# End of an attention mixer reordered: depthwise taps, a group's copy, the first tokens' sum and rows

### What is the reference?

```python
def sparse_attn_conformer_mixer(h, w_in, ..., w_out, cos, sin):
    u = h @ w_in
    q, kc, vc, ks, vs, kw, vw, gt, cf = jnp.split(u, offs, axis=-1)
    gates = jax.nn.sigmoid(gt).reshape(bsz, t, NSA_HEADS, 3)
    o_nsa = native_sparse_attention(heads(q), kvs(kc), ..., gates, ...)
    #   per query: gate0 * o_compressed + gate1 * o_selected + gate2 * o_window
    a, b = jnp.split(cf, 2, axis=-1)
    z = a * jax.nn.sigmoid(b)
    z = causal_dwconv(z, conf_dw) + conf_dw_b          # 31 taps, 512 channels
    z = jax.nn.silu(layer_norm(z, conf_ln_g, conf_ln_b))
    return jnp.concatenate([o_nsa, z], axis=-1) @ w_out
```

### Which lines change?

The 93 taps on VectorE are issued in a new order, given by a table: chunks 0 and 1 in turn, then chunk 2 in turn with one of the others, so that nearly no tap follows one of its own chunk. In steps 2 and 3 five taps are issued instead of two. The copy of the third group moves from step 26 to 24, the first tokens' sum from 27 to 26, the finishing of the second tokens' weights from 30 to 27, and their compressed branch's product from step 27 to 26 on TensorE. TensorE's last three taps of chunk 3 move from step 27 to 29, and there the first rows (0, 0) follow, ahead of the last values in step 32. The rows (1, 0) move from behind the channel mean to ahead of it. The first tokens' turn no longer waits for the second tokens' compressed product. ScalarE's high copy of the first turn goes ahead of its other copies in step 29.

```diff
--- before.py
+++ after.py
@@ -1051,9 +1051,9 @@
         HI_STEP = {7: (OUT1, 0), 9: (OUT1, 1), 11: (OUT1 + 1, 0), 17: (OUT1 + 1, 1), 27: (OUT1 + 2, None)}
         LO_STEP = {10: (OUT1, 0), 14: (OUT1, 1), 18: (OUT1 + 1, 0), 28: (OUT1 + 1, 1)}
         HID_STEP, HT_STEP, GELU_STEP, TANH_STEP, W2_STEP = (3, 11), (4, 12), (5, 13), (7, 15), (9, 18)
-        KCT_STEP, SC_STEP, CS_STEP, PCT_STEP, OC_STEP = 15, 17, 20, 24, (25, 27)
-        FIN_STEP, OC_SUM_STEP, SUM_STEP, OT_STEP = (18, 30), (25, 27), 27, 28
-        GROUP_STEP, CONV3_REST, LATE_STEP = (10, 18, 26), 30, (10, 12, 14)
+        KCT_STEP, SC_STEP, CS_STEP, PCT_STEP, OC_STEP = 15, 17, 20, 24, (25, 26)
+        FIN_STEP, OC_SUM_STEP, SUM_STEP, OT_STEP = (18, 27), (25, 27), 26, 28
+        GROUP_STEP, CONV3_REST, LATE_STEP = (10, 18, 24), 30, (10, 12, 14)
         STEPS1, FOUR_STEP = range(-2, 33), [-2, 0, 4, 8, 12, 16, 20, 24, 28, 32]
 
         TURN_STEP, VALUE_STEP = range(1, 30, 4), range(4, 33, 4)
@@ -1158,12 +1158,18 @@
 
             def branches_T(i):
                 pe.wait_ge(oacc_ready, i + 1)
-                pe.wait_ge(fin_v, 2)
                 if i:
                     pe.wait_ge(oT_lo, 1)
                 for c in range(4):
                     mm = nc.tensor.transpose(ps[:, 7, c * P:(c + 1) * P], oacc[:, i, c * P:(c + 1) * P], ident[:, :])
                 mm.then_inc(oT_done, 1)
+
+            def branch_rows(j, i):
+                pe.wait_ge(lo_ready, OUT1 + j + 1)
+                for h in range(2):
+                    mm = rows_part(OUT1 + j, yhi, ylo, 2 * j, i, h, j == 0, False)
+                if i:
+                    mm.then_inc(tile_used, 1)
 
             for m in STEPS1:
                 if m in CMP_STEP:
@@ -1188,7 +1194,7 @@
                     f = VALUE_STEP.index(m)
                     pair_pv(pe, jobs1, 0, 2 * f)
                     pair_pv(pe, jobs1, 0, 2 * f + 1)
-                if m % 2 and 0 < m < 2 * len(CONV3_AT) - 2:
+                if m % 2 and 0 < m < 2 * len(CONV3_AT) - 4:
                     if m == 1:
                         pe.wait_ge(z_ready, 4)
                         pe.wait_ge(z3_lo, 1)
@@ -1254,21 +1260,16 @@
                                      start=True, stop=True).then_inc(oc_done, 1)
                 if m == OT_STEP:
                     branches_T(0)
-            def branch_rows(j, i):
-                pe.wait_ge(lo_ready, OUT1 + j + 1)
-                for h in range(2):
-                    mm = rows_part(OUT1 + j, yhi, ylo, 2 * j, i, h, j == 0, False)
-                if i:
-                    mm.then_inc(tile_used, 1)
-
-            pe.wait_ge(pT_copied, PAIRS1)
-            pe.wait_ge(oT_lo, 1)
-            branch_rows(0, 0)
+                if m == OT_STEP + 1:
+                    conv3(range(CONV3_AT[-2], CONV3_AT[-1]))
+                    pe.wait_ge(oT_lo, 1)
+                    branch_rows(0, 0)
+
+            branch_rows(1, 0)
             pe.wait_ge(conv3_step, 1)
             channel_mean(zc, slice(0, T), ps[:, 5, T:2 * T],
-                         ((3, 0), (0, 2 * TAPS0 + 3 * (CONF_K - TAPS0)), (1, 0), (2, 3 * CONF_K)))
+                         ((3, 0), (2, 3 * CONF_K - 4), (1, 3 * CONF_K - 1), (0, 3 * CONF_K)))
             branches_T(1)
-            branch_rows(1, 0)
 
             for i in range(NT):
                 pe.wait_ge(ln_sq, i + 1)
@@ -1285,6 +1286,16 @@
             last_half(pe, 3, OUT1 + 2, yhi, ylo, 4, yhi, ylo, 6)
 
         KC_AT, TAPS0 = 384, 14
+
+        chunks = [0, 1] * TAPS0
+        for pair in range(30):
+            chunks += [2, pair % 2]
+        chunks += [2, 1, 0, 1, 0]
+        TAP_ORDER, taken, ended = [], [0] * 3, [0] * 3
+        for s, c in enumerate(chunks):
+            TAP_ORDER.append((c, taken[c], ended[c]))
+            taken[c], ended[c] = taken[c] + 1, s + 1
+        assert taken == [CONF_K] * 3
 
         def m1_loads(sp, late):
 
@@ -1374,6 +1385,8 @@
                     nc.scalar.activation(hid[:, 0, :, :],
                                          ps[:, 7, 0:64].rearrange("p (c n) -> p c n", c=2)[:, :, 0:2 * N_CMP],
                                          ACT.Copy).then_inc(hid_copied, 1)
+                if m == OT_STEP + 1:
+                    branches_hi(act, 0)
                 if m in TURN_STEP:
                     f = TURN_STEP.index(m)
                     for p in range(2 * f, 2 * f + 2):
@@ -1430,8 +1443,6 @@
                 if m in GROUP_STEP:
                     g = GROUP_STEP.index(m)
                     group_out(act, g, obr[:, g // 2, g % 2, :])
-                if m == OT_STEP + 1:
-                    branches_hi(act, 0)
             nc.scalar.activation(warm[:, 0:1], eps[:, 0:1], ACT.Sqrt)
             branches_hi(act, 1)
             for i in range(NT):
@@ -1475,23 +1486,13 @@
                                                    ps[:, (1, 3)[pair], f * T:(f + 1) * T], ALU.add, ALU.mult)\
                         .then_inc(z_ready, 1)
 
-            conv_at = [0]
-
+            taps_at = [0]
 
             def conf_taps(count):
 
-                for _ in range(count):
-                    s = conv_at[0]
-                    if s >= 3 * CONF_K:
-                        return
-                    conv_at[0] += 1
-                    r = s - 2 * TAPS0
-                    if r < 0:
-                        k, c, last_of = s // 2, s % 2, s - 1
-                    elif r < 3 * (CONF_K - TAPS0):
-                        k, c, last_of = r // 3 + (TAPS0 if r % 3 < 2 else 0), r % 3, s - 1 if r < 3 else s - 2
-                    else:
-                        k, c, last_of = r - 2 * (CONF_K - TAPS0), 2, s
+                for s in range(taps_at[0], min(taps_at[0] + count, len(TAP_ORDER))):
+                    taps_at[0] += 1
+                    c, k, last_of = TAP_ORDER[s]
                     src, w = zp[:, c, k:k + T], dwv[:, k, c:c + 1]
                     if k == 0:
                         dve.wait_ge(z_ready, c + 1)
@@ -1700,7 +1701,7 @@
                     compressed(OC_SUM_STEP.index(m))
                 if m == CONV3_REST:
                     conf_taps(3 * CONF_K)
-                conf_taps(2 - (m in LO_STEP))
+                conf_taps(5 if m in (2, 3) else 2 - (m in LO_STEP))
             dve.wait_ge(fin_v, 2)
             dve.wait_ge(fin_p, 4)
             nc.vector.tensor_tensor(oacc[:, 1, :], oacc[:, 1, :], ot[:, 0, :], ALU.add).then_inc(fin_v, 1)
```

### What does the profiler show before the change?

The page is one execution under the profiler, slowest core; times in us unless marked ns, Lnnn a source line. Parts: engine busy times, 40 slices in busy tenths (PEclk is TensorE's granted clock), DMA queues, the critical chain, the costliest instruction groups (busy, mean ns, idle before and its releaser), DMA issues.

```text
span 970.7 us, 17117 instructions
## 1 busy us (share of the span) xinstructions
PE 960.0 (99%) x7053; PEld 858.6 (88%) x7053; DVE 610.2 (63%) x827; ACT 485.9 (50%) x729; POOL 216.9 (22%) x177
## 2 busy tenths in 40 slices
PE   9999999999999998999999999999999999999998
PEld 8989999999889896899999997778787878999996
DVE  5867554554589899764445447747574646856664
ACT  6446434434364475743443446456545555647452
POOL 0005980000023330000000000414662704920100
PEclk9999999999999999999999999999999999999999
DMA  8764855656554522365565573555455635562461
GB/s 274 221 224 149 275 176 180 196 186 195 190 180 159 175 88 75 126 231 176 186 202 174 186 239 116 198 172 175 142 172 172 190 108 174 176 210 94 136 213 43
DMA packets 119635, 168.73 MB, mean 174 GB/s; under 512 B 5556, under 2 KB 88596, under 8 KB 119572
## 3 DMA queue, kind: packets, MB, share of 16 engines
q1 hardware_dynamic: 119140, 167.66, 53.3%
q10 hardware_dynamic: 432, 0.19, 0.1%
HBM read 165.38 MB, written 2.46 MB: 173 GB/s over the span
## 4 chain that ended last, share of the span: by engine, by line
PE 92%; DVE 4%; ACT 1%; POOL 1%; DMA 1%; issue 1%; SPq 0%; ACTq 0%; DVEq 0%
PE ps L465 26%; PE ps L467 25%; PE ps L466 25%; PE ps L919 2%; PE ps L906 2%; PE ps L892 2%; DVE wlo_sb L445 1%; POOL b_inv_sb L2455 1%; PE ps L553 1%; DMA raw_sb<-w_in_even 1%; PE ps L492 1%; PE ps L566 1%; PE ps L726 1%; PE ps L2077 1%; PE ps L563 1%; PE ps L558 1%
## 5 line engine op out<-in xcount | busy, mean ns | idle before, releaser
L445 DVE TENSOR_TENSOR wlo_sb<-raw_sb,whi_sb 128x2048 fp32r<-128x2048 f32 x143 | 332.7, 2328 | 201.1 <-ACT whi_sb L422 201.1
L422 ACT ACTIVATE whi_sb<-raw_sb 128x2048 fp32r<-128x2048 f32 x143 | 273.9, 1916 | 180.6 <-PE ps L467 163.3
L465 PE MATMUL ps<-hhi_sb,whi_sb 128*128 128x256 f32 x992 | 278.4, 281 | 0.9 <-DVE wlo_sb L445 0.5
L466 PE MATMUL ps<-hlo_sb,whi_sb 128*128 128x256 f32 x992 | 276.9, 279 | 0.0
L467 PE MATMUL ps<-hhi_sb,wlo_sb 128*128 128x256 f32 x992 | 276.8, 279 | 0.0
L465 PEld LDWEIGHTS ps<-hhi_sb,whi_sb 128*128 128x128 f32 x992 | 186.5, 188 | 3.0 <-issue 1.2
L466 PEld LDWEIGHTS ps<-hlo_sb,whi_sb 128*128 128x128 f32 x992 | 186.5, 188 | 0.9
L467 PEld LDWEIGHTS ps<-hhi_sb,wlo_sb 128*128 128x128 f32 x992 | 186.4, 188 | 0.0
L465 PE MATMUL ps<-whi_sb,hhi_sb 128*128 128x512 f32 (+2 forms) x304 | 119.6, 394 | 0.3 <-DVE qkl_sb L2341 0.2
L467 PE MATMUL ps<-whi_sb,hlo_sb 128*128 128x512 f32 (+2 forms) x304 | 116.8, 384 | 0.0
L466 PE MATMUL ps<-wlo_sb,hhi_sb 128*128 128x512 f32 (+2 forms) x304 | 116.7, 384 | 0.0
(11 more groups left out here) (335 smaller groups left out, 1345.8 us busy)
## 6 DMA issues: line engine op xcount, KB each, us to landing
raw_sb<-w_in SPq DMA_DIRECT2D x45, 1024.0 KB, 5.2
raw_sb<-ffn_gate SPq DMA_DIRECT2D x22, 1024.0 KB, 5.3
raw_sb<-ffn_up SPq DMA_DIRECT2D x22, 1024.0 KB, 5.3
raw_sb<-ffn_down SPq DMA_DIRECT2D x22, 1024.0 KB, 5.0
raw_sb<-w_in_even SPq DMA_DIRECT2D x8, 1024.0 KB, 8.4
raw_sb<-w_in_odd SPq DMA_DIRECT2D x8, 1024.0 KB, 5.1
raw_sb<-w_branch SPq DMA_DIRECT2D x6, 1024.0 KB, 5.1
scratch_sb<-bias_rows_dram SPq DMA_DIRECT2D x40, 128.0 KB, 3.0
```

Source lines behind the costliest of these rows:

```text
L422: nc.scalar.activation(place(whi, n0), in_raw(n0), ACT.Copy).then_inc(hi_ready, 1)
L445: nc.vector.tensor_tensor(place(wlo, n0), in_raw(n0), place(whi, n0).bitcast(F32), ALU.subtract).then_inc(lo_ready, 1)
L465: nc.tensor.matmul(dst, l_hi, r_hi, start=first, stop=False)
L466: nc.tensor.matmul(dst, l_hi, r_lo, start=False, stop=False)
```

### How fast was the old version?

| | before |
|---|---|
| time, median of 3 runs | 974.19 us (973.27 to 974.43) |
| span of the profiled execution | 970.7 us |
| TensorE (PE) busy | 960.0 us, 99% |
| VectorE (DVE) busy | 610.2 us, 63% |
| ScalarE (ACT) busy | 485.9 us, 50% |
| GpSimd (POOL) busy | 216.9 us, 22% |
| granted TensorE clock | 9 tenths or more of full speed in all 40 slices |
| 360 to 368 us, PE / DVE busy | 7.97 / 7.48 us of 8 |
| 368 to 376 us, PE / DVE busy | 4.33 / 7.41 us of 8 |
| 376 to 384 us, PE / DVE busy | 7.93 / 7.80 us of 8 |

### What happened to the run time?

The kernel needs nearly the same time, 0.21% more.

| | before | after |
|---|---|---|
| time, median | 974.43 us (21 runs) | 976.14 us (21 runs) |
| ratio, 95% interval | | 1.0021 (1.0014 to 1.0028) |
| profiled execution: its own time | | 976.08 us |
| its span | 970.7 us | 974.3 us |
| PE / DVE busy | 960.0 / 610.2 us | 963.0 / 608.7 us |

The account below looks back on a forecast made before the run. TensorE was taken to bound the kernel everywhere (99% busy). The terms gave +1.2 us at the squares and about +1.9 us at the last half's rows, less a little for alternating taps: +1.6 us, 975.8 us, range 972.7 to 978.0.

Parts of the forecast that it names:

- the two likely cases: Whole kernel's time: within 0.2% of before, chance 0.44, or slower by over 0.2%, chance 0.40.
- last half: Last half's output rows, end of the stretch: about 1.9 us later, with nothing later giving it back.
- The early waits: TensorE's gaps up to the first output rows: about 3.6 us in total instead of 3.7 us.
- the output rows: First tokens' rows on TensorE: start about 1.2 us earlier than 375.49, after a new gap of about 1.6 us.
- The third group's copy: Before the values of step 28: TensorE's 1.80 us wait for this copy goes.
- The first tokens' sum: VectorE's sum before the first turn: about 1.7 us earlier, without two taps of 0.5 us and a 0.6 us product ahead.
- The wait before the squares: Between channel mean and squares: TensorE idle about 1.3 us; the squares come 1.2 us later.
- The norm's chain behind it: VectorE after the deviation: second turn's low part and the 2.28 us split push the norm about 2.0 us back.
- taps that alternate between chunks: VectorE's taps, 4 in 2.04 us when serial: alternating takes a little off, bringing the forecast to +1.6 us.
- The rival of the prediction: VectorE's end over 1.5 us earlier than counted, both early gaps close, 972.3 us; faster by over 0.2% had chance 0.16.

### Why was the prediction right, and where a term was off?

The forecast was 1.6 us slower (975.8 us), with a range of 972.7 to 978.0 us; the kernel took 976.14 us against 974.43 us, ratio 1.0021 (1.0014 to 1.0028). Of the two likely cases, within 0.2% (0.44) and slower by more (0.40), the interval does not single out one.

**The main cause** is the move of one block of output rows (2.9 us of TensorE work) from behind the channel mean to ahead of it. Between the mean and the squares lie VectorE's deviation and ScalarE's squares, and the block had covered that time. The traces show it in both directions: that move alone, in the kernel before, gave a wait of 1.20 us and a last half of the output products 1.49 us later; the changed kernel with that move undone reached the last half 0.19 us ahead of the kernel before. The timed runs bear out the first direction (974.86 us, ratio 1.0015, 1.0006 to 1.0025) and leave the second open (974.85 us, ratio 1.0011, 0.9996 to 1.0026).

**The early waits were only moved.** The prediction counted 3.6 us of gaps up to the output rows instead of 3.7 us. In the changed kernel with the mean put back ahead of the second block of rows, at full clock, they measured 1.91 + 1.75 = 3.66 us, against 1.80 + 1.07 + 0.25 + 0.58 = 3.70 us before. The third group's copy did stop being waited for (1.80 us gone). The first tokens' sum was forecast about 1.7 us earlier and came 1.43 us earlier, but the turn itself could start 2.12 us earlier (369.87 instead of 371.99 us), because it also no longer waited for the second tokens' product on VectorE. This only shares out the gaps differently between the turn and the rows. VectorE, which is busy without a break there, still had the second tokens' weights, a product, a tap and a half split ahead of the low part of the turn. TensorE arrived sooner at a door that opened at nearly the same time. The rows started 1.24 us earlier (forecast: 1.2), and only because the last values (about 1.1 us) had gone behind them, which is no gain.

**The wait before the squares** was forecast at about 1.3 us and measured 1.21 us; the squares started 1.17 us later (forecast: 1.2).

**The norm's chain behind it** is the term that was mis-sized. The norm's reciprocal on VectorE came 2.08 us later, as forecast (2.0), because the 2.28 us low split stood ahead of it behind the deviation. But the last half came 1.53 us later and not 1.9 us. The step that failed is the one from reciprocal to last half: it took for granted that a later reciprocal moves all behind it by as much. In the kernel before, the first silu had stood behind ScalarE's table load, from 385.96 to 387.24 us, and a short warm-up instruction, not behind VectorE (squares, reciprocal, table load, warm-up, silu):

```profile
383.60 1.95 PE L1133 MATMUL ps<-scratch_sb,onesd_sb 128*128 128x128 f32 x16
...
385.09 0.95 DVE L1721 RECIPROCAL scratch_sb<-scratch_sb 128x128 f32<-128x128 f32 x1 [0.56 <-ACT scratch_sb L1443]
...
385.96 1.28 ACT L1445 ACT_TABLE_LOAD   x1
...
387.26 0.20 ACT L1445 ACTIVATE warm_sb<-eps_sb 128x1 f32<-128x1 f32 x1
387.37 0.87 ACT L1451 ACTIVATE scratch_sb<-scratch_sb,vec_sb 128x128 f32<-128x128 f32 x2
```

In the changed kernel VectorE's normalised values (L1724) end last, and the silu follows them, not the table load:

```profile
387.66 1.28 ACT L1456 ACT_TABLE_LOAD   x1
...
388.56 0.69 DVE L1724 TENSOR_TENSOR scratch_sb<-scratch_sb 128x512 f32<-128x512 f32 x1
388.95 0.20 ACT L1456 ACTIVATE warm_sb<-eps_sb 128x1 f32<-128x1 f32 x1
...
389.28 0.88 ACT L1462 ACTIVATE scratch_sb<-scratch_sb,vec_sb 128x128 f32<-128x128 f32 x2
```

So the silu moved by only 389.28 - 0.41 - 387.37 = 1.50 us, and 0.58 us of the delay went into that slack. ScalarE's high split, VectorE's low split and the last half follow the silu one upon the other, 1.5 us later each. The changed kernel with its third output tile's low split taken ahead of the mean shows the same from the other side: 0.80 us off the reciprocal gave 0.23 us at the last half. The table load lasted 1.28 us in each of these traces. The Trainium skill (ScalarE activation tables: per-element evaluation and per-set limits, the section "What a function is on this engine") puts a switch between table sets at 1283 ns; the trace agrees.

That the total came so near is in part luck. The forecast took 0.3 us off its 1.9 us for taps that alternate between chunks. VectorE's low part of the first turn, which opens the output rows, came 1.18 us earlier, as the forecast had counted without this gain, and behind the rows VectorE stood idle, so the traces show no such 0.3 us in the stretch; the mis-sized chain happened to be off by about as much.

**The half clock** behind the new 1.91 us wait looked like a rival cause. In the traced execution it was not one. It stretched the turn from 0.66 to 1.11 us and the next turns from 1.04 to 1.92 us, but the output rows still had to wait for VectorE, 0.17 us instead of 1.75 us. With TensorE's last three taps put back to their old step, the traced execution had a wait of 0.8 us ahead of the turn, the full clock and the whole loss, and the kernel took 976.35 us, ratio 1.0023.

**The rival of the prediction** (VectorE's end running more than 1.5 us earlier, for 972.3 us) did not occur. The six more taps done in steps 2 and 3 filled 2.42 us in which VectorE had stood idle, and VectorE reached the maximum of step 24 at 366.23 - 0.41 = 365.82 instead of 365.95 us. Each later step issues its two taps as before, so the lead showed only when the taps ran out, where it was not wanted: VectorE then stood idle for 3.66 us, until the last values were done, and for 3.29 us, until the mean was.

What stays open: whether the other parts of the change together cost or win anything in the median. With the mean put back, the last half of the stretch was reached 0.19 us sooner in the one traced execution, and the three executions at full clock had a median of 973.00 us against 973.31 us before; but four of the twelve executions took about 978 us, each with a mean clock of 0.996 or 0.997, and no run shows whether the reordered early part brings these about.

### What carries over to other kernels?

A block of independent work on the bounding engine has its worth by what it stands between: keep it between a producer and the consumer that must wait for two other engines, not ahead of the producer. Before moving work to close a gap, ask which engine opens the next door; if that engine is busy without a break, the gap only changes its place. And when a delay is carried down a chain, look at each step for the other input it also waits for (here a table load), since that slack swallows part of it.

### What did the runs show of the hardware?

The granted clock of TensorE fell to half of full speed, 1.2 instead of 2.4 GHz, for about 3.4 us at a time, and not in every execution of the same kernel. Behind the same wait of 1.91 us, with the same work around it, the changed kernel's profiled execution had it from 370.3 to 373.7 us and that of the changed kernel with the mean put back had not; a wait of 2.85 us, in the kernel with TensorE's last three taps put back, was not followed by one. In the kernel with the low split ahead of the mean it came 1.5 us after a wait of 1.77 us had ended, in the midst of dense work. The Trainium skill (TensorE: Matmul & The Clock Gate, the section "What's actually happening") knows exactly these two speeds; the traces agree: 1.00 and 0.50 are the only levels in them, and a 0.65 in a table by windows is a window that holds both. A dip costs what no later wait covers: nearly nothing in the changed kernel's profiled execution, 1.50 us in the one with the split ahead. The mean clock of an execution was below 1.000 in 18 of 21 of the changed kernel and in 18 of 35 of the kernel before. Taken together, the four kernels with the new early waits had it in 45 of 57 executions, the two with the old ones in 23 of 47; that the longer waits make the drops more frequent is a guess from these counts, which no run tests by itself. The sign of the comparison does not hang on this: among the executions with a mean clock of 1.000, the kernel before had a median of 973.31 us (17 of them), the changed kernel 975.23 us (3, from 974.92 to 975.36), and with the mean put back 973.00 us (3, from 972.92 to 973.15). Three executions are few, and only the traces say where the difference arises.

A tap on VectorE took about 0.50 us in a row of taps on the same chunk (four in 2.04 us) and about 0.40 us where two chunks alternate (14 in 5.64 us, in steps 0 to 3 of the changed kernel). Where three chunks rotate, in the kernel before, it was about 0.41 us (8 in 3.25 us). Which part of this is the dependence was not measured by itself.
